# Sparse attention of a two-block transformer: attention weights in four buffers, the last head's transposes moved

**Trace summary.** One profiled execution on the slowest core, in us unless ns is written; L12 is line 12 of the kernel. 1 busy time (PEld: TensorE's weight loads), 2 busy tenths in 40 slices (PEclk: granted clock), 3 DMA queues, 4 the chain that ended last, 5 costly groups with the idle time before them and its releaser, 6 DMA issues.

```text
span 3636.4 us, 63323 instructions
## 1 busy us (share of the span) xinstructions
PE 3459.7 (95%) x21770; PEld 3026.5 (83%) x21770; DVE 2325.8 (64%) x3755; ACT 1840.3 (51%) x2784; POOL 510.8 (14%) x546
## 2 busy tenths in 40 slices
PE   9997999999999999999999999999579999999998
PEld 7885888888888888878888888888468788888887
DVE  5687665555555766775665565778975665565566
ACT  4466454545454654544554454554554554444443
POOL 0000400111114100214000001134012000000105
PEclk9998999999999999999999999998589999999999
DMA  6561545555555555434455555553035465555555
GB/s 212 168 187 46 179 142 195 184 190 183 193 185 191 168 190 172 160 129 156 146 189 191 187 188 189 195 192 102 25 107 188 139 193 191 185 190 188 185 187 188
DMA packets 176004, 615.99 MB, mean 169 GB/s; under 512 B 18998, under 2 KB 28280, under 8 KB 175624
## 3 DMA queue, kind: packets, MB, share of 16 engines
q1 hardware_dynamic: 173180, 609.35, 51.4%
q10 hardware_dynamic: 2700, 4.96, 0.5%
HBM read 611.35 MB, written 2.88 MB: 169 GB/s over the span
## 4 chain that ended last, share of the span: by engine, by line
PE 88%; DVE 9%; ACT 1%; issue 1%; DMA 0%; POOL 0%; ACTq 0%; DVEq 0%; SPq 0%; POOLq 0%
PE bank L1873 53%; PE bank L1876 27%; PE m L1896 2%; DVE prod L1656 1%; DVE w_lo L1006 1%; DVE st L1659 1%; DVE st L1661 1%; PE m L1898 1%; PE m L1886 1%; ACT w_hi L428 0%; DVE y L1033 0%; PE m L2114 0%; DVE s_att L1257 0%; PE m L2384 0%; PE m L2285 0%
## 5 line engine op out<-in xcount | busy, mean ns | idle before, releaser
L1006 DVE TENSOR_TENSOR w_lo<-w_raw,w_hi 128x1024 fp32r<-128x1024 f32 x1086 | 1335.9, 1251 | 819.8 <-ACT w_hi L428 813.7
L1873 PE MATMUL bank<-act,w_hi 128*128 128x512 f32 x6016 | 1514.4, 394 | 8.6 <-DVE w_lo L1006 7.9
L428 ACT ACTIVATE w_hi<-w_raw 128x1024 fp32r<-128x1024 f32 x1090 | 1130.1, 1055 | 394.0 <-PE bank L1876 351.4
L1873 PEld LDWEIGHTS bank<-act,w_hi 128*128 128x128 f32 x6016 | 1084.2, 189 | 207.9 <-DVE w_lo L1006 8.9
L1876 PEld LDWEIGHTS bank<-act,w_lo 128*128 128x128 f32 x6016 | 822.2, 191 | 58.9
L1876 PE MATMUL bank<-act,w_lo 128*128 128x256 f32 x6016 | 840.2, 283 | 0.0
L1873 PE MATMUL bank<-ffn,w_hi 128*128 128x512 f32 x2432 | 613.5, 393 | 1.2 <-DVE w_lo L1010 1.0
L437 ACT ACTIVATE low<-bank 128x256 f32<-128x256 f32 x542 | 207.8, 383 | 782.1 <-PE bank L1876 781.2
L1873 PEld LDWEIGHTS bank<-ffn,w_hi 128*128 128x128 f32 x2432 | 436.7, 189 | 78.7 <-DVE w_lo L1010 1.2
L1014 DVE TENSOR_TENSOR ev<-bank,low 128x256 f32<-128x256 f32 x468 | 198.2, 424 | 249.4 <-ACT low L437 243.5
L1876 PEld LDWEIGHTS bank<-ffn,w_lo 128*128 128x128 f32 x2432 | 334.0, 190 | 25.1
(11 more groups left out here) (403 smaller groups left out, 2492.3 us busy)
## 6 DMA issues: line engine op xcount, KB each, us to landing
w_raw<-stream SPq DMA_DIRECT2D x1148, 512.0 KB, 3.4
bias<-toeplitz SPq DMA_DIRECT2D x4, 512.0 KB, 8.9
out<-res SPq DMA_DIRECT2D x4, 512.0 KB, 2.9
res<-x_t SPq DMA_DIRECT2D x2, 512.0 KB, 9.1
res<-x_t ACTq DMA_DIRECT2D x2, 512.0 KB, 11.4
bias<-toeplitz SPq DMA_DIRECT2D x4, 256.0 KB, 12.1
b_raw<-s_b ACTq DMA_DIRECT2D x1, 1024.0 KB, 6.6
c_raw<-s_c ACTq DMA_DIRECT2D x1, 1024.0 KB, 4.8
```

Source lines behind the costliest of these rows:

```text
L428: a(w_hi[:, q, :], w_raw[:, q, :], ACT.Copy).then_inc(hi_ready, 1)
L1006: e.tensor_tensor(w_lo[:, q, :], w_raw[:, q, :], w_hi[:, q, :].bitcast(F32), ALU.subtract).then_inc(lo_ready, 1)
L1873: mm(bank[w][:, 0:2 * n], w_hi[:, q, wt], x(h * hk + k, 0, 2 * n), start=(h == 0 and k == 0), stop=False)
```

**Timings so far.**

| what | value |
|---|---|
| median of 3 runs | 3639.76 us (3639.36 to 3640.39) |
| the profiled execution, its own time | 3638.22 us |
| its span in the trace | 3636.4 us |
| PE busy in the span | 3459.7 us, 95% |
| DVE busy | 2325.8 us, 64% |
| ACT busy | 1840.3 us, 51% |
| first and last write of `s_att` by L1257 | 274.5 and 346.1 us |
| mean granted TensorE clock | 0.968 |

**Computes.**

```python
def nsa_mixer(q, k_c, v_c, k_s, v_s, k_w, v_w, gates, ..., rel_bias):
    ...
    p_c = jax.nn.softmax(s_c, axis=-1) * any_c              # compressed keys, 15 of them
    o_c = jnp.einsum('bgrsn,bngd->bsgrd', p_c, vc)
    ...
        s = jnp.einsum('bqgrd,bgqkd->bgrqk', qc, ks) * scale + bias      # selected blocks
        s = jnp.where((dist >= 0)[:, :, None], s, NEG_INF)
        pr = jax.nn.softmax(s, axis=-1)
        return jnp.einsum('bgrqk,bgqkd->bqgrd', pr, vs)
    ...                                                     # window branch: the same with kw, vw
    # result: the three branches, each times its gate, added up
```

**Modification.** The weights `s_att` get four buffers instead of two: two in the old place and two in a place that is free in this stage. Head `hh` uses the pair of buffers `hh // 2 % 2`, and in it the buffer `hh % 2`. VectorE's wait before writing head `it` is for the transposes of head `it-4`. At the end of the loop TensorE transposes the last head before it forms the results of the seventh pair, and ScalarE copies these transposes before it copies the seventh pair's results out.

```diff
-    s_att = at("s_att", A + 40, [P, 2, 2, 384])
+    s_first, s_more = at("s_first", A + 40, [P, 2, 2, 384]), at("s_more", A + 88, [P, 2, 2, 384])
+
+    def s_att(hh):
+        return (s_first, s_more)[hh // 2 % 2][:, hh % 2, :, :]
...
# ScalarE, loop over it in range(NH + 1)
-                if it >= 4 and it % 2 == 0:
+                if it >= 4 and it % 2 == 0 and it < NH:
                     att_result(it // 2 - 2)
                 if it:
                     att_copy(it - 1)
+                if it == NH:
+                    att_result(NH // 2 - 2)
...
# VectorE
-                    if it >= 2:
-                        v.wait_ge(sem("pt_mm"), 2 * it - 2)
+                    if it >= 4:
+                        v.wait_ge(sem("pt_mm"), 2 * it - 6)
                     for at_ in range(2):
                         v.wait_ge(sem("s_mm"), 4 * (it // 2) + 2 * at_ + b + 1)
-                        e.scalar_tensor_tensor(s_att[:, b, at_, :], score_bank[b][at_][:, 0:384], HD ** -0.5, bias[:, it, :], ALU.mult, ALU.add).then_inc(sem("s_bias"), 1)
+                        e.scalar_tensor_tensor(s_att(it)[:, at_, :], score_bank[b][at_][:, 0:384], HD ** -0.5, bias[:, it, :], ALU.mult, ALU.add).then_inc(sem("s_bias"), 1)
...
# TensorE, loop over it in range(NH + 2)
                 if it % 2 == 0 and it + 2 < NH:
                     pair_scores(it // 2 + 1)
-                if it >= 3 and it % 2:
+                if it == NH:
+                    pair_results(NH // 2 - 2)
+                elif it >= 3 and it % 2 and it != NH - 1:
                     pair_results(it // 2 - 1)
```

More of the change, by code:

```diff
@@ L612, in att_exp @@
                         n = 8 * b + 2 * qb + at_
-                        last = a(s_att[:, b, at_, c], s_att[:, b, at_, c], ACT.Exp, bias=stat[:, 64 + n:65 + n],
+                        last = a(s_att(hh)[:, at_, c], s_att(hh)[:, at_, c], ACT.Exp, bias=stat[:, 64 + n:65 + n],
                                  accum_out=stat[:, 96 + n:97 + n])
@@ L1262, in _ @@
                     v.wait_ge(sem("s_bias"), 2 * it + 2)
-                    e.tensor_reduce(stat[:, 80 + 8 * b:82 + 8 * b], s_att[:, b, :, 0:128], AX.X, ALU.max).then_inc(sem("att_top"), 1)
-                    e.tensor_reduce(stat[:, 82 + 8 * b:84 + 8 * b], s_att[:, b, :, 128:384], AX.X, ALU.max).then_inc(sem("att_top"), 1)
+                    e.tensor_reduce(stat[:, 80 + 8 * b:82 + 8 * b], s_att(it)[:, :, 0:128], AX.X, ALU.max).then_inc(sem("att_top"), 1)
+                    e.tensor_reduce(stat[:, 82 + 8 * b:84 + 8 * b], s_att(it)[:, :, 128:384], AX.X, ALU.max).then_inc(sem("att_top"), 1)
                 if it:
@@ L1280, in _ @@
                         f = stat[:, 128 + 8 * o + 2 * qb:130 + 8 * o + 2 * qb]
-                        e.tensor_tensor(s_att[:, o, :, c], s_att[:, o, :, c],
+                        e.tensor_tensor(s_att(it - 1)[:, :, c], s_att(it - 1)[:, :, c],
                                         f.unsqueeze(2).to_broadcast([P, 2, c.stop - c.start]), ALU.mult).then_inc(sem("att_p"), 1)
@@ L2113, in transposes @@
                     for n in range(3):
-                        last = nc.tensor.transpose(m[2 + at_][:, 128 * n:128 * n + 128], s_att[:, hh % 2, at_, 128 * n:128 * n + 128], ident[:, :])
+                        last = nc.tensor.transpose(m[2 + at_][:, 128 * n:128 * n + 128], s_att(hh)[:, at_, 128 * n:128 * n + 128], ident[:, :])
                     last.then_inc(sem("pt_mm"), 1)
```

**Outcome.** Run time stayed within half a per cent, down by 0.25%.

| what | before | after |
|---|---|---|
| median time, 11 runs each | 3639.97 us (3638.31 to 3641.89) | 3631.26 us (3628.92 to 3634.30) |
| ratio after to before | | 0.9975, 95% interval 0.9967 to 0.9982 |
| profiled execution, its own time | 3638.22 us | 3632.22 us |
| its span in the trace | 3636.4 us | 3630.4 us |
| VectorE idle before it writes the weights, until a transpose ends | 12.6 us, 13 times | none |

The change saves 8.7 us between the medians. The profiled executions are 6.0 us apart: that of before lies 1.8 us under its median, that of after 1.0 us over its own. So in the traces the gain is split by stretches, and the medians tell its size.

What follows compares the result with a forecast made beforehand. The prediction took a loop around VectorE, not TensorE, to bound the kernel between about 275 and 352 us. It summed 10.5 - 1.3 - 1.4 = 7.8 us saved, giving 3632.0 us, range 3628.5 to 3636.5.

Steps and rivals of the forecast that it cites:

- The loop, forecast at 10.5 us less 1.3: Loop over the heads: 10.5 us of VectorE's 12.6 us of waits comes back, less 1.3 us for TensorE's lateness.
- 2.1 us for the first four heads: First four heads of the loop: 2.1 us of the 12.6 stays, behind a weight conversion and a reciprocal.
- 1.3 us for TensorE's low clock inside the loop: In the loop: TensorE has less slack at low clock, and its lateness, no longer hidden, takes 1.3 us off.
- The end of the loop, forecast to cost 1.4 us: Reorder at the loop's end: TensorE waits 0.9 us for transposes, and m4's copy is unhidden for 0.5 us; 1.4 us back.
- The way to the other side: Denser loop mostly at TensorE's low clock: waits return on ScalarE copies, the tail's 1.4 us stays; 3641 us.

**Why the prediction was right, and where a step of it was not.**

**The outcome.** 3632.0 us was forecast with a range of 3628.5 to 3636.5; the kernel took 3631.26 us, 8.7 us less than before. The main cause is the wait of VectorE that the four buffers removed: with two buffers it stood idle 12.6 us in 13 waits until TensorE had transposed the head two before. With the four buffers and without the new order the kernel took 3628.78 us against 3640.18; with the four buffers and the old wait put back it took 3640.21 against 3639.59, no gain. So it is the wait, and no other effect of the buffers shows.

**The loop, forecast at 10.5 us less 1.3.** The step was right in its main mechanism, the wait, and low in its size. Near the loop's end the time from one head's write to the next was to fall from 4.17 to 3.20 us; it fell to 3.21. ScalarE's work was to fit just barely; it does, with 9.86 of 10 us busy and exponentials that follow each other 3.21 us apart. Two things had been taken off the 12.6 us.

- 2.1 us for the first four heads, where a weight conversion and a reciprocal stand in the way. From the second head's write (282.39 us before, 282.90 after) to the fifth's (298.07 and 296.42), 2.16 us of the 3.37 us of waits came back, so 1.2 us stayed. VectorE now idles there 0.41 us until ScalarE has done its part of the weight conversion, as was said, and 0.74 us for ScalarE's exponentials; the reciprocal takes as long as before. Another 0.51 us is lost since the second head's write came later in this execution.
- 1.3 us for TensorE's low clock inside the loop. It was not paid: from the fifth head's write to the last scaling the time fell from 52.15 to 42.90 us, which is all of the 9.2 us of waits there. The granted clock was 1.00 from 300 to 340 us, where the kernel before had 0.83 in two of the four 10 us windows. The higher clock was not needed for that: with the four buffers and the old order it was 0.83 from 300 to 310 us, and the same stretch of the loop took 42.91 us. So TensorE had more slack in the loop than the term assumed.

So the last scaling began 10.90 us earlier, not 9.2.

**The end of the loop, forecast to cost 1.4 us.** This is the step that missed most. Its sign and its two mechanisms were right: TensorE now waits for VectorE's last scaling before it may transpose the last head (1.57 us; 0.9 was forecast), and ScalarE's copy of the bank m[4], which holds one pair's results, stands unhidden between the last two pairs' results (0.60 us; 0.5 was forecast). TensorE and ScalarE take their instructions in program order, so the seventh pair's results (heads 12 and 13), whose inputs were there, stand behind the last head's transposes. The Trainium skill says this in "PSUM — Partial Sum Buffer", section "Engine vs sequencer instructions": the other engines' queues are first in, first out, and matmuls start and finish in program order. The trace agrees: the seventh pair's results start at 341.87, behind transposes that started at 340.41, when VectorE had released them.

Its size was wrong: the tail, from the start of the last scaling to the start of the norm's square root, took 16.22 us instead of 12.06, which is 4.16 us. Two things make it up.

- The order itself: 2.0 us in the traces at half clock (14.18 us with four buffers and the old order), 2.3 us at full clock (9.45 against 11.76 us, both with TensorE kept busy by added matmuls).
- The clock, which the prediction had placed in the loop and not in the tail: the other 2.1 us, the difference between the 14.18 us of four buffers with the old order and the 12.06 us of the kernel before. TensorE idles 1.90 and 1.57 us before the last two heads' transposes, and the granted clock is 0.68 in the tail where it was 0.82 (0.52 from 340 to 350 us, so 1.2 instead of 2.4 GHz nearly all of that time). In the kernel before it was down for the seventh pair's results and up again for the last pair's; now it is down for both. With the idle time filled by seven matmuls whose result nothing reads, the clock was 1.00, and the tail took 11.76 us.

The new order alone, with two buffers and the old wait, made the kernel 3.1 us slower, and that holds both costs: its tail took 16.09 us at a granted clock of 0.66.

The Trainium skill describes the pattern in "TensorE: Matmul & The Clock Gate", section "HAM oscillation — how this bites in real kernels": work that comes in bursts with idle time between them makes the next burst begin at the low clock. The trace agrees in part: the last head's transposes, behind 1.57 us of idle time, began at half clock (1.53 us), and with the idle time filled they took 0.87 us; but those of the head before, behind 1.90 us, were still at full clock (0.88 us).

**The sum.** Loop -10.90, tail +4.16: -6.74 us at the square root in the traced executions, and -6.0 at the end of their spans. Between the medians it is -8.7. The forecast of -7.8 lies between these. That it is so close is partly luck, since its two misses, 1.7 us too little gain in the loop and 2.8 us too little cost in the tail, have opposite signs.

**The way to the other side**, TensorE at low clock through most of the denser loop for 3641 us, did not come. The granted clock was low only in the loop's first turns (0.54 from 280 to 290 us, 0.67 in the kernel before) and at its end, and with four buffers and the old order a window at 0.83 in between cost the loop nothing.

**What to carry to other kernels.**

A wait for a buffer that shows as idle time once per turn of a loop, on one of the engines that bound the loop, is worth nearly its whole sum if the next engine's work still fits into the shorter turn (here all of the 9.2 us behind the fifth head's write, and 2.2 of 3.4 us before it, where other work stood in the way); read that from the busy windows and check it by putting the wait back over the new buffers. Where a loop runs out, let an engine take the work whose inputs are there, and not the work that its neighbour is still preparing: moving one block of transposes ahead of matmuls whose inputs were there cost 2 to 3 us here. Price the code behind a shortened loop at both of TensorE's clock levels, since the idle time at the loop's end can set the clock for it.

**What the runs showed of the hardware that I had not expected.**

In the kernel after, TensorE's idle times of 1.90 and 1.57 us, before groups that start 2.45 us apart, went before a fall of the granted clock to half that lasted from about 340 to 351 us, though TensorE worked from 340.41 on with no idle time longer than 0.60 us. With the old order and four buffers a single idle time of 1.90 us stood right ahead of the fall (0.58 from 340 to 350 us), and with four added matmuls in that place the idle time was 0.18 us and the clock stayed up (1.00). In the kernel before, 2.86 us of idle time stood ahead of the fall, which lasted only until about 355 us, 6 us after the transposes that show it first. So the fall came in all three, and the new thing is how long it lasted. Why it lasted longer behind the shorter idle times stays open.

What the fall costs was 4.7 us of the tail in one pair of traces (14.18 against 9.45 us, same order) and 4.5 us in the other (16.22 against 11.76), and the whole times of these profiled executions differ by as much (4.6 and 4.8 us), but the medians differ by only 2.4 and 2.8 us. The executions of one kernel also differ with the mean granted clock: those of the full change go from 3628.92 us at 0.970 to 3634.30 us at 0.966. Whether the fall at the end of the loop comes in each of them, no trace here shows.
